# A hybrid encoder trunk: sums of squares and the gate's sigmoid moved behind the probabilities in the last three steps of mixing

## The chip, the cores and the metric

One core of one Trainium2 chip runs the whole program. The metric is the device time of one execution in microseconds (us); the program is timed several times and the median is compared. A separate execution is taken with the hardware profiler, and all rows of the trace come from that one. The engines are TensorE (PE; its weight loads are PEld), VectorE (DVE), ScalarE (ACT), GpSimd (POOL) and SyncE (SP), which issues most transfers. Each works through its own queue and waits on semaphores that others raise.

## The reference

Two layers over 2048 tokens of width 1024. Each layer mixes the tokens and then applies a mixture of experts:

```python
for l in range(DEPTH):
    h = rms_norm(x, norm_mix[l])
    proj = jnp.einsum('bsd,de->bse', h, w_in[l])
    q_a, k_a, v_a, u_b, q_c, k_c, v_c, g_c = jnp.split(proj, IN_SPLITS, axis=-1)
    y_a = sliding_window_sink_attention(q_a, k_a, v_a, q_norm[l], k_norm[l], sinks[l])
    y_b = multiscale_pool(u_b, pool_w[l], pool_scale[l])
    y_c = retention(q_c, k_c, v_c, g_c, pos)
    mix = jnp.concatenate([y_a, y_b, y_c], axis=-1)
    x = x + jnp.einsum('bse,ed->bsd', mix, w_out[l])
    x = x + moe_ffn(rms_norm(x, norm_ffn[l]), router_w, router_b, w_gate[l], w_up[l], w_down[l])
```

The attention norms its queries and keys per head (`q = rms_norm(q.reshape(b, s, ATT_HEADS, HEAD_DIM), q_gain)`), takes a softmax over 128 keys and a sink, and multiplies the probabilities with the values. The retention ends in `return silu(g) * rms_norm(inner + cross)`. The experts are 32, of which each token takes two from one group.

## The kernel before

The tokens are 16 tiles of 128 rows. In each layer the mixing is a loop of 18 steps, unrolled, from 0 to 17. Step `s` has three parts: `front` (s < 16) prepares tile s, `back` (0 < s <= 16) does attention and retention of tile s-1, and `tail` (s > 1) routes tile s-2. Every engine has its own function `step` with these parts written out by hand in one order; the order of its instructions is that of the code, and no scheduler moves them. After the loop come the experts, a loop over 32 on TensorE.

In the steps 2 to 13 TensorE fills its gaps with the factored input projection of later tiles (`factor`, L1706). In steps 14 and 15 the filling is the projection of tile 15 (`whole`, L1677), and in step 16 only pieces of the output product (`project`, L1772) and the router.

A back step goes like this, with the lines of the kernel before:

- TensorE turns queries, keys and the rope rows (L1631, then `pe_qkrT`); VectorE copies the turned rope rows (L1287, `rT`), ScalarE the queries and keys.
- TensorE makes the attention scores (L1860) and the retention scores (L1869, L1873), and raises `pe_scores`.
- VectorE masks the retention scores (L1299, waits `pe_scores`), takes the maxima of the attention scores (L1309), and raises `neg_max`.
- ScalarE takes the exponentials with those maxima (L950, L952), and raises `exp_done`.
- VectorE turns h of an earlier tile for the router (L1265), makes the gate's sigmoid (L1329, a reciprocal L1331, L1333; waits `exp_gate`), and then the probabilities (L1336 waits `exp_done`, L1338, L1340; `probs_ready`).
- VectorE scales queries and keys of the next tile (`qk_scaled`, L1214, L1217), updates the state (L1347, L1349, `kvd_read`), norms the retention (L1355 and the lines of `rstd`) and writes `z` (L1359, `z_ready`). GpSimd multiplies `z` with the gate (L721).
- TensorE turns the probabilities (L1631), fills once more, and multiplies them with the values (L1933), which waits for `pT_ready`, `vw_ready` and `z_ready`: its result goes to the bank that VectorE reads for `z`. Then it turns the gated retention, and makes the output product (L1772).
- VectorE routes a tile (L1414 to L1457) and adds the residual (`add_x`, L1255); ScalarE squares the new row, VectorE norms it (`norm_2`), and the next step's rope copy follows in VectorE's queue.

In step 16 TensorE turns h of tile 14 (`h2T_turn`, L1758) before the probabilities; it waits for `kvd_read`.

`qk_sums` computes the factor by which `qk_scaled` scales: squares (L1206), their sums (L1208) and a reciprocal root by Newton's steps (`rstd`, L1113 to L1129). It needs columns of the projection that are ready a step before.

Of the kernel before, what the change touches and what calls it, by code (L numbers as in the profile page):

```python
# [23 lines left out]
TILES = SEQ // P  # L24
# [3 lines left out]
QW, KVW, UW, RW = 512, 128, 256, 256  # L28
# [3 lines left out]
RV0, RG0 = RQ0 + 2 * RW, RQ0 + 3 * RW  # L32
# [34 lines left out]
ALU = mybir.AluOpType  # L67
# [98 lines left out]
def program(nc, x, small, w_in, w_out, w_gate, w_up, w_down, consts_d, rot_d, pads_d, out):  # L166
# [6 lines left out]
    with ExitStack() as ctx:  # L173
# [3 lines left out]
        def sem(name):  # L177
            return ctx.enter_context(nc.semaphore(name))
# [44 lines left out]
        def part(phase, n):  # L223
            at = used[phase]
            used[phase] = at + n
            assert used[phase] <= ARENA, used
            return arena[:, at:at + n]
# [28 lines left out]
        eg, sg = part("mix", 256), part("mix", 256)  # L256
# [59 lines left out]
        exp_gate, silu_ready, yc_ready = sem("exp_gate"), sem("silu_ready"), sem("yc_ready")  # L316
# [81 lines left out]
        def wait_columns(wait, l, t, n):  # L398

            s = t - 2 + t % 2 + n // 2  # L400
            if t < WHOLE or t == TILES - 1:
                wait(act_out, whole_out(l, t, n))
            elif t % 2:
                wait(*((act_out, act_of(l, s, 3)) if n % 2 else (dve_out, dve_of(l, s, 0))))
            else:
                wait(dve_out, dve_of(l, s, 1 if n % 2 else 2))

        def rows_of(t):

            return proj[0 if t == TILES - 1 else t % 4]  # L410
# [686 lines left out]
        def _(e):  # L1097
            v = nc.vector
# [10 lines left out]
            def rstd(dst, src, n):  # L1109

                w = dst.shape[1]
                val, y, t, half = newton[:, 0:w], newton[:, 16:16 + w], newton[:, 32:32 + w], newton[:, 15:16]
                v.tensor_scalar(val, src, 1.0 / n, EPS, ALU.mult, ALU.add)  # L1113
                e.drain()
                v.tensor_scalar(t.bitcast(I32), val.bitcast(I32), 1, None, ALU.logical_shift_right)
                if w == 1:
                    v.tensor_scalar(half, val, -0.5, None, ALU.mult)
                e.drain()
                v.tensor_scalar(y.bitcast(I32), t.bitcast(I32), -1.0, float(0x5f3759df), ALU.mult, ALU.add)
                e.drain()  # L1120
                for k in range(3):
                    if w == 1:
                        v.scalar_tensor_tensor(out=t, in0=y, scalar=y, in1=half, op0=ALU.mult, op1=ALU.mult)
                    else:
                        v.tensor_tensor(t, y, y, ALU.mult)  # L1125
                        e.drain()
                        v.scalar_tensor_tensor(out=t, in0=t, scalar=-0.5, in1=val, op0=ALU.mult, op1=ALU.mult)  # L1127
                    e.drain()
                    v.scalar_tensor_tensor(out=dst if k == 2 else y, in0=t, scalar=1.5, in1=y, op0=ALU.add, op1=ALU.mult)  # L1129
                    e.drain()  # L1130

            def bc(ap, shape):
                return ap.to_broadcast(shape)

            e.wait_ge(consts_full, 16)
            with e.Fori(0, DEPTH) as l:
# [65 lines left out]
                def qk_sums(s):  # L1202

                    wait_columns(e.wait_ge, l, s, 0)
                    wait_columns(e.wait_ge, l, s, 1)
                    v.tensor_tensor(sq, rows_of(s)[:, 0:640], rows_of(s)[:, 0:640], ALU.mult)  # L1206
                    e.drain()
                    v.tensor_reduce(stat[:, 52:62], sq.rearrange("p (h d) -> p h d", h=10), X, ALU.add)  # L1208
                    e.drain()
                    rstd(stat[:, 52:62], stat[:, 52:62], HD)  # L1210

                def qk_scaled(s):

                    v.tensor_tensor(qn.rearrange("p (h d) -> p h d", h=8), rows_of(s)[:, 0:512].rearrange("p (h d) -> p h d", h=8),  # L1214
                                    bc(stat[:, 52:60].unsqueeze(2), [P, 8, HD]), ALU.mult)
                    for k in range(2):
                        v.tensor_tensor(kn.rearrange("p (g k d) -> p g k d", g=2, k=2)[:, :, k],  # L1217
                                        rows_of(s)[:, 512:640].rearrange("p (h d) -> p h d", h=2),
                                        bc(stat[:, 60:62].unsqueeze(2), [P, 2, HD]), ALU.mult)
                    e.drain().then_inc(qk_ready, 1)  # L1220

                def norm_2(s, o):

                    t0 = l * TILES + s
                    e.wait_ge(sumsq_2, t0)
                    rstd(stat[:, 5:6], stat[:, 4:5], D)
                    v.tensor_scalar(stat[:, 1:2], stat[:, 5:6], -1.0, None, ALU.mult).then_inc(r2_ready, 1)
                    if s == TILES:
                        return
                    if isinstance(s, int) and s == 1:  # L1230
                        e.wait_ge(pad_rows, PAD_STORES * 16)
                    else:
                        e.wait_ge(h_stored, (t0 - 1) * 16)
                    v.tensor_scalar(h2n, xr[o], stat[:, 5:6], None, ALU.mult).then_inc(h2n_ready, 1)
# [22 lines left out]
                def step(s, b, front, back, tail):  # L1257
                    t0 = l * TILES + s
# [29 lines left out]
                    if s == TILES:  # L1288
                        add_x(TILES - 1, b, 0)
                        place(l, TILES - 1, o, bA)  # L1290
                    if front and back:
                        qk_sums(s)
                    if s in FACTORED:
                        finish_columns(s, 0)
# [22 lines left out]
                    if tail and s != TILES:  # L1317
                        if back:
                            h2T_in()
                        else:  # L1320
                            norm_2(TILES, 1 - TILES % 2)
                            e.wait_ge(pe_numbers, l + 1)
                            spot(0)
                    if s == TILES:
                        add_x(TILES - 1, b, 1)
                    if back:

                        e.wait_ge(exp_gate, t0)
                        v.tensor_scalar(eg, eg, 1.0, None, ALU.add)  # L1329
                        e.drain()  # L1330
                        v.reciprocal(eg, eg)  # L1331
                        e.drain()
                        v.tensor_tensor(sg, eg, rows_of(s - 1)[:, RG0:RG0 + RW], ALU.mult).then_inc(silu_ready, 1)  # L1333

                        e.wait_ge(exp_done, t0)
                        v.tensor_tensor(stat[:, 24:32], stat[:, 24:32], stat[:, 40:48], ALU.add)  # L1336
                        e.drain()
                        v.reciprocal(stat[:, 24:32], stat[:, 24:32])  # L1338
                        e.drain()
                        v.tensor_tensor(pr.rearrange("p a g n -> p (a g) n"), pr.rearrange("p a g n -> p (a g) n"),  # L1340
                                        bc(stat[:, 24:32].unsqueeze(2), [P, 8, P]), ALU.mult).then_inc(probs_ready, 1)
                    if front and back:
                        qk_scaled(s)
                    if back:
# [115 lines left out]
                def place(l, s, b, bank=bE):  # L1460

                    t0 = l * TILES + s

                    def pay_in():

                        e.wait_ge(slots_free, t0 - 1)
                        v.tensor_scalar(pay[b][:, :].bitcast(F32).rearrange("p (k c) -> p k c", k=2)[:, :, 1], stat[:, 6:8],
                                        stat[:, 3:4], None, ALU.mult)
                        v.tensor_copy(pay[b][:, :].rearrange("p (k c) -> p k c", k=2)[:, :, 0], tok[:, :])
                        e.drain()  # L1470

                    if s <= TILES:
                        pay_in()
                    e.wait_ge(pe_rank, t0 - 1)
                    v.tensor_tensor(slots, bank[:, 384:416], base[:, :], ALU.add)
                    e.drain()
                    if s == TILES + 1:
                        spot(1)
                    v.tensor_tensor(base[:, :], bank[:, 416:448], base[:, :], ALU.add)
                    v.tensor_tensor_reduce(junk, oh1, slots, 1.0, 0.0, ALU.mult, ALU.add, slotf[:, 0:1])  # L1480
                    e.drain()
                    v.tensor_tensor_reduce(junk, oh2, slots, 1.0, 0.0, ALU.mult, ALU.add, slotf[:, 1:2])
                    e.drain().then_inc(rank_read, 1)
                    if s > TILES:
                        weigh_experts()
                        pay_in()
                    v.tensor_copy(sloti[b][:, :], slotf).then_inc(slots_ready, 1)  # L1487
                    v.tensor_scalar(tok[:, :], tok[:, :], float(4 * P), None, ALU.add)
# [598 lines left out]
```

## Time and profile before

| what | value |
|---|---|
| median of 3 runs | 3119.93 us (3119.26 to 3121.33) |
| the profiled execution, its span | 3121.26 us, 3119.40 us |
| TensorE busy | 3062.1 us (98%) |
| VectorE busy | 1561.3 us (50%) |
| ScalarE busy | 604.4 us (19%) |
| GpSimd busy | 1048.0 us (34%) |
| steps 14 to 17 and the start of the experts, first layer | from about 690 to 819 us |
| the same, second layer | from about 2248 to 2376 us |

Busy times are of the whole span; in the mixing steps VectorE is busy for most of the time, in the experts little. The chain that ended last is 77% TensorE and 13% VectorE. The granted clock of TensorE reads 1.00 at its upper level (2.4 GHz) and 0.50 at its lower (1.2 GHz).

### The profile page before, as it was taken

The page shows a single profiled execution, that of the slowest core. Times are in us where ns is not written, and L with a number is a line of the kernel's source. Part 1 is how long each engine was busy: PE and PEld are TensorE (multiplying, and loading weights), DVE is VectorE, ACT ScalarE, POOL GpSimd, SP SyncE. Part 2 cuts the span into 40 slices and gives each one's busy share as a digit, 9 for nine tenths or more (in the row PEclk, how much of TensorE's full clock was granted, in tenths as well). Part 3 has the DMA queues.
Part 4 walks back from the last instruction along what each step waited for, and adds up shares of the span by engine and source line. Part 5 has one row for each costly group of instructions (what it writes and reads, how often), then busy time and mean ns, then how long its engine had stood idle before and what let it go on. Part 6 is the DMA issues. An engine that isn't in the chain of part 4 may idle for free.

```text
span 3119.4 us, 56002 instructions
## 1 busy us (share of the span) xinstructions
PE 3062.1 (98%) x18204; PEld 2184.6 (70%) x18204; DVE 1561.3 (50%) x4620; ACT 604.4 (19%) x1902; POOL 1048.0 (34%) x1250
## 2 busy tenths in 40 slices
PE   9999999999899999999999999999988999999998
PEld 4554555555699999888755555555547999998886
DVE  5688888877422222211156888888773222222111
ACT  1222222222111111111113223222221111111111
POOL 0132132133255556432202222221332555564322
PEclk9999999999999999999999999999999999999999
DMA  8756656652789999999865566566527899999996
GB/s 308 263 186 235 237 182 240 237 183 96 268 283 306 316 320 350 344 349 352 310 232 191 183 226 245 181 233 238 185 106 265 278 304 317 320 350 345 345 355 217
DMA packets 248192, 817.18 MB, mean 262 GB/s; under 512 B 68016, under 2 KB 121264, under 8 KB 188720
## 3 DMA queue, kind: packets, MB, share of 16 engines
q1 hardware_dynamic: 201776, 735.73, 63.6%
q0 software_dynamic: 46112, 77.70, 10.7%
q8 instruction: 154, 2.52, 0.3%
q14 instruction: 150, 1.23, 0.1%
HBM read 718.87 MB, written 95.56 MB: 261 GB/s over the span
## 4 chain that ended last, share of the span: by engine, by line
PE 77%; DVE 13%; DVEq 4%; issue 3%; DMA 2%; POOL 0%; ACT 0%; SPq 0%; ACTq 0%; POOLq 0%
PE bank L2006 31%; PE bank L1706 12%; PE bank L2046 9%; PE bank L1772 8%; PE bank L2036 6%; PE bank L1677 6%; PE bank L1631 1%; DVE newton L1125 1%; DVE newton L1127 1%; PE bank L1899 1%; PE bank L1860 1%; DVE newton L1129 1%; DVE arena L1152 1%; PE bank L1933 1%; DVE arena L1331 1%
## 5 line engine op out<-in xcount | busy, mean ns | idle before, releaser
L2006 PEld LDWEIGHTS bank<-arena,wts 128*128 128x128 f32 x8192 | 988.3, 192 | 22.2 <-issue 22.2
L2006 PE MATMUL bank<-arena,wts 128*128 128x128 f32 (+7 forms) x8192 | 992.4, 283 | 7.9 <-DVE arena L1585 7.2
L1706 PE MATMUL bank<-wts 128*128 128x512 f32 x1056 | 473.8, 599 | 3.8 <-DVE arena L1200 0.9
L1608 DVE TENSOR_TENSOR arena<-arena,bank 128x128 f32<-128x128 f32 (+6 forms) x64 | 19.2, 300 | 904.4 <-ACT arena L1086 904.4
L1772 PE MATMUL bank<-wts,arena 128*128 128x512 f32 x1024 | 456.1, 598 | 1.6 <-ACT arena L1024 1.6
L1706 PEld LDWEIGHTS bank<-wts 128*128 128x128 f32 x1056 | 193.8, 190 | 230.0 <-issue 214.8
L825 POOL DMA_INDIRECT arena<-hrows,arena x288 | 293.2, 1018 | 167.8 <-issue 154.2
L1772 PEld LDWEIGHTS bank<-wts,arena 128*128 128x128 f32 x1024 | 189.2, 190 | 215.4 <-issue 212.8
L721 POOL TENSOR_TENSOR arena<-arena 128x256 f32<-128x256 f32 x32 | 23.1, 721 | 830.5 <-DVEq L1361 830.5
L850 POOL DMA_INDIRECT out<-arena x176 | 275.1, 1563 | 56.1 <-issue 51.2
L2046 PE MATMUL bank<-arena,wts 128*128 128x135 f32 (+6 forms) x2176 | 280.0, 289 | 0.0
L2046 PEld LDWEIGHTS bank<-arena,wts 128*128 128x128 f32 x2176 | 276.6, 190 | 0.0
L1677 PE MATMUL bank<-wts,arena 128*128 128x512 f32 x512 | 227.9, 598 | 0.9 <-DVEq L1164 0.9
L2036 PE MATMUL bank<-wts,arena 128*128 128x512 f32 x480 | 211.0, 592 | 0.0
L805 POOL TENSOR_TENSOR arena<-tab,quarter 128x5 int32<-128x5 int32 (+2 forms) x62 | 20.0, 323 | 471.3 <-DMA out<-arena 426.9
L1677 PEld LDWEIGHTS bank<-wts,arena 128*128 128x128 f32 x512 | 95.8, 192 | 110.8 <-issue 109.2
L1086 ACT ACTIVATE arena<-bank 128x256 f32<-128x256 f32 (+6 forms) x64 | 25.7, 402 | 695.9 <-PE bank L2006 695.9
L2036 PEld LDWEIGHTS bank<-wts,arena 128*128 128x128 f32 x480 | 88.9, 190 | 100.4 <-issue 100.4
L1582 DVE STREAM_TRANSPOSE arena<-arena 128x256 f32<-128x256 f32 x288 | 128.1, 445 | 28.7 <-DMA arena<-hrows,arena 9.7
L1078 ACT ACTIVATE arena<-arena,tab 128x256 f32<-128x256 f32 x176 | 73.9, 495 | 324.1 <-DVEq L1597 324.1
L1706 PE MATMUL bank<-wts,arena 128*128 128x512 f32 x288 | 128.3, 595 | 0.0
L787 POOL DMA_INDIRECT table<-pay,sloti x64 | 63.8, 997 | 189.8 <-DVE sloti L1487 178.2
(259 smaller groups left out, 3265.0 us busy)
## 6 DMA issues: line engine op xcount, KB each, us to landing
wts<-in_w_gate SPq DMA_DIRECT2D x128, 1024.0 KB, 10.2
wts<-in_w_up SPq DMA_DIRECT2D x128, 1024.0 KB, 13.4
wts<-in_w_down SPq DMA_DIRECT2D x128, 1024.0 KB, 17.3
wts<-wt SPq DMA_DIRECT2D x96, 1024.0 KB, 6.7
wts<-in_w_in SPq DMA_DIRECT2D x88, 1024.0 KB, 8.3
hrows<-arena SPq DMA_DIRECT2D x36, 512.0 KB, 7.5
out<-arena SPq DMA_DIRECT2D x36, 512.0 KB, 3.8
wt<-arena SPq DMA_DIRECT2D x16, 1024.0 KB, 4.1
```

The costliest lines, as they stand in the source:

```text
L787: e.indirect_dma_start(table, bass.IndirectOffsetOnAxis(ap=sloti[b][:, k:k + 1].bitcast(U32), axis=0), pay[b][:, 2 * k:2 * k + 2], None).t ...
L825: e.indirect_dma_start(xg[b][:, g * PIECE:(g + 1) * PIECE], None, hpieces, bass.IndirectOffsetOnAxis(ap=piece[:, i, g:g + 1].bitcast(U32), ...
L850: e.indirect_dma_start(opieces, bass.IndirectOffsetOnAxis(ap=piece[:, i, g:g + 1].bitcast(U32), axis=0), ysb[b][:, g * PIECE:(g + 1) * PIE ...
L1078: a(y, y, ACT.Copy, scale=tab[:, i, g, 1:2].bitcast(F32)).then_inc(y_scaled, 1)
L1125: v.tensor_tensor(t, y, y, ALU.mult)
L1582: v.transpose(windows(xT_all[b], g * step, DC, 32 * GMAX, 32), x_piece)
L1677: i = mm(bIP[n % 2][:, :], hT[:, d], weights, start=(d == 0), stop=(d == DC - 1))
L1706: i = mm(bIP[j in (1, 3, 6)][:, :], own[:, d], ring[k % SLOTS][:, d], start=(d == 0 and j in (0, 1, 3)), stop=(d == 3), skip_group_check=True)
L1772: i = mm(bIP[k][:, :], dT[o][:, d - 4] if d in (4, 5) else mixT[:, d], wout[:, d, 512 * k:512 * k + 512], start=(n == 0), stop=(n == DC - 1))
L2006: return mm(gu_at(f, k, w), lhs, xT[:, d, 0:w], start=start, stop=(d == DC - 1), skip_group_check=True)
L2036: j = mm((bF, bIP0)[k][:, :], hTm[:, f, 0:w], columns[:, 2 * k:2 * k + 2], start=(f == 0), stop=(f == FC - 1))
L2046: j = mm(dst, lhs, hTm[:, f, 0:w], start=(f == 0 and d % 3 == 0), stop=(f == FC - 1), skip_group_check=True)
```

## The change

`qk_sums(s)` moves in steps 14 and 15 from in front of the masking of the retention scores to behind the probabilities, directly in front of `qk_scaled(s)`. The sigmoid becomes a function `silu`, called in steps 14, 15 and 16 behind the probabilities instead of in front of them. Steps 1 to 13 stay.

```diff
+                def silu(s):
+                    e.wait_ge(exp_gate, l * TILES + s)
+                    v.tensor_scalar(eg, eg, 1.0, None, ALU.add)
+                    e.drain()
+                    v.reciprocal(eg, eg)
+                    e.drain()
+                    v.tensor_tensor(sg, eg, rows_of(s - 1)[:, RG0:RG0 + RW], ALU.mult).then_inc(silu_ready, 1)
...
-                    if front and back:
+                    if front and back and s < TILES - 2:
                         qk_sums(s)
...
                     if back:
-                        e.wait_ge(exp_gate, t0)
-                        v.tensor_scalar(eg, eg, 1.0, None, ALU.add)
-                        e.drain()
-                        v.reciprocal(eg, eg)
-                        e.drain()
-                        v.tensor_tensor(sg, eg, rows_of(s - 1)[:, RG0:RG0 + RW], ALU.mult).then_inc(silu_ready, 1)
+                        if s < TILES - 2:
+                            silu(s)
                         e.wait_ge(exp_done, t0)
...
                                         bc(stat[:, 24:32].unsqueeze(2), [P, 8, P]), ALU.mult).then_inc(probs_ready, 1)
+                        if s >= TILES - 2:
+                            silu(s)
+                    if front and back and s >= TILES - 2:
+                        qk_sums(s)
                     if front and back:
                         qk_scaled(s)
```

VectorE's queue in step 14 of the kernel before, from the rope copy to the start of the sums' reciprocal root; `arena` is the working memory, `bank` a bank of PSUM, `stat` and `newton` hold statistics, and a semaphore that is waited for stands in brackets:

```order
L1287 COPY arena<-bank 128x512 [waits pe_qkrT]
L406 REGISTER_ALU
L406 REGISTER_ALU [waits dve_out]
L1206 TENSOR_TENSOR arena<-arena 128x640 [waits dve_out]
L1208 TENSOR_REDUCE stat<-arena 128x10
L1113 TENSOR_SCALAR newton<-stat 128x10
```

The same queue further on, from the last maxima to the scaling of the queries:

```order
L1315 TENSOR_TENSOR stat<-par,stat 128x8
L1264 ISA
L1265 STREAM_TRANSPOSE wts<-wts 128x4x8x32 [waits hq_full]
L1329 TENSOR_SCALAR arena<-arena 128x256 [waits exp_gate]
L1331 RECIPROCAL arena<-arena 128x256
L1333 TENSOR_TENSOR arena<-arena 128x256
L1336 TENSOR_TENSOR stat<-stat 128x8 [waits exp_done]
L1338 RECIPROCAL stat<-stat 128x8
L1340 TENSOR_TENSOR arena<-arena,stat 128x1024
L1214 TENSOR_TENSOR arena<-arena,stat 128x512
```

VectorE's queue in step 14 of the changed kernel, whose lines are numbered anew (L1296 is the rope copy, L1308 the masking, L1341 the first of the probabilities, L1225 the first of the sigmoid):

```order
L1296 COPY arena<-bank 128x512 [waits pe_qkrT]
L1308 TENSOR_TENSOR arena<-bank,cst 128x2x128 [waits pe_scores]
...
L1274 STREAM_TRANSPOSE wts<-wts 128x4x8x32 [waits hq_full]
L1341 TENSOR_TENSOR stat<-stat 128x8 [waits exp_done]
L1343 RECIPROCAL stat<-stat 128x8
L1345 TENSOR_TENSOR arena<-arena,stat 128x1024
L1225 TENSOR_SCALAR arena<-arena 128x256 [waits exp_gate]
L1227 RECIPROCAL arena<-arena 128x256
L1229 TENSOR_TENSOR arena<-arena 128x256
L406 REGISTER_ALU
L406 REGISTER_ALU [waits dve_out]
L1206 TENSOR_TENSOR arena<-arena 128x640 [waits dve_out]
```

The wait for the scores now stands right behind the rope copy, the wait for the exponentials right behind the router's transpose, and the sigmoid and the sums behind the probabilities. The scaling, the state and `z` follow the sums as before.

VectorE's queue in step 16, before and then changed, from the first of sigmoid or probabilities to the reading of the state (L1347, now L1356):

```order
L1329 TENSOR_SCALAR arena<-arena 128x256 [waits exp_gate]
L1331 RECIPROCAL arena<-arena 128x256
L1333 TENSOR_TENSOR arena<-arena 128x256
L1336 TENSOR_TENSOR stat<-stat 128x8 [waits exp_done]
L1338 RECIPROCAL stat<-stat 128x8
L1340 TENSOR_TENSOR arena<-arena,stat 128x1024
L1347 TENSOR_TENSOR arena<-bank,arena 128x128 [waits pe_ykv]
```

In the changed kernel:

```order
L1341 TENSOR_TENSOR stat<-stat 128x8 [waits exp_done]
L1343 RECIPROCAL stat<-stat 128x8
L1345 TENSOR_TENSOR arena<-arena,stat 128x1024
L1225 TENSOR_SCALAR arena<-arena 128x256 [waits exp_gate]
L1227 RECIPROCAL arena<-arena 128x256
L1229 TENSOR_TENSOR arena<-arena 128x256
L1356 TENSOR_TENSOR arena<-bank,arena 128x128 [waits pe_ykv]
```

The three instructions of the sigmoid have changed places with the three of the probabilities; nothing else moved.

## Rows read from the trace of the kernel before

**Rows 1.** TensorE's waits, whole run: waiter <- releaser, us in total, times, longest us

```profile
PE bank L2006 <- DVE arena L1585: 7.2, 2, 3.7
PE bank L1631 <- DVE arena L1340: 6.9, 4, 1.7
...
PE bank L1783 <- DVEq L1269: 3.0, 4, 0.9
...
PE bank L1933 <- DVEq L1361: 2.4, 2, 1.2
```

**Rows 2.** VectorE's timeline, steps 14 to 16: start us, us, engine, line, operation [idle before]

```profile
696.34 0.81 DVE L1206 TENSOR_TENSOR arena<-arena 128x640 f32<-128x640 f32 x1
...
701.07 0.76 DVE L1299 TENSOR_TENSOR arena<-bank,cst 128x256 f32<-128x256 f32 x2
...
705.71 0.29 DVE L1329 TENSOR_SCALAR arena<-arena 128x256 f32<-128x256 f32 x1
...
708.26 0.16 DVE L1336 TENSOR_TENSOR stat<-stat 128x8 f32<-128x8 f32 x1
...
709.91 0.69 DVE L1214 TENSOR_TENSOR arena<-arena,stat 128x512 f32<-128x512 f32 x1
...
711.12 0.29 DVE L1347 TENSOR_TENSOR arena<-bank,arena 128x128 f32<-128x128 f32 x1
...
715.11 0.49 DVE L1359 TENSOR_TENSOR arena<-bank,stat 128x128 f32<-128x128 f32 x2
...
731.81 0.69 DVE L1255 TENSOR_TENSOR arena<-arena,bank 128x512 f32<-128x512 f32 x1 [1.49 <-PE bank L1772]
...
755.90 0.49 DVE L1359 TENSOR_TENSOR arena<-bank,stat 128x128 f32<-128x128 f32 x2
...
776.43 0.29 DVE L1329 TENSOR_SCALAR arena<-arena 128x256 f32<-128x256 f32 x1
...
780.62 0.28 DVE L1347 TENSOR_TENSOR arena<-bank,arena 128x128 f32<-128x128 f32 x1
...
2272.98 0.49 DVE L1359 TENSOR_TENSOR arena<-bank,stat 128x128 f32<-128x128 f32 x2
```

**Rows 3.** ScalarE's timeline, first and last exponential of step 14, last of step 16

```profile
704.21 0.37 ACT L950 ACTIVATE arena<-bank,stat 128x128 f32<-128x128 f32 x1 [10.26 <-DVEq L1316]
...
706.96 0.24 ACT L952 ACTIVATE stat<-stat 128x8 f32<-128x8 f32 x1
...
777.76 0.24 ACT L952 ACTIVATE stat<-stat 128x8 f32<-128x8 f32 x1
```

**Rows 4.** TensorE's timeline, steps 14 to 16 of layer one, step 14 of layer two

```profile
697.09 0.59 PE L1873 MATMUL bank<-arena 64*128 64x64 f32 x8
...
710.05 1.97 PE L1631 MATMUL bank<-cst,arena 128*128 128x128 f32 x8 [1.73 <-DVE arena L1340]
...
716.13 1.09 PE L1933 MATMUL bank<-arena 128*64 128x128 f32 x16
...
756.97 1.09 PE L1933 MATMUL bank<-arena 128*64 128x128 f32 x16
...
781.08 1.95 PE L1758 MATMUL bank<-cst,arena 128*32 128x128 f32 x64 [0.38 <-DVEq L1348]
...
2273.64 1.09 PE L1933 MATMUL bank<-arena 128*64 128x128 f32 x16 [1.20 <-DVEq L1361]
```

**Rows 5.** Five stretches: length, PE busy (instructions), PEclk, DMA share, GB/s

```profile
709.00:715.00 6.00, 4.95 (x14) 0.72 0.00 0
750.00:756.00 6.00, 5.17 (x14) 0.72 0.00 0
843.00:849.00 6.00, 5.68 (x29) 0.72 0.96 347
2400.00:2410.00 10.00, 9.37 (x46) 0.68 0.95 343
2266.00:2276.00 10.00, 7.08 (x39) 1.00 0.25 77
```

## The prediction

> **What bounds the kernel now.** I began with the table of TensorE's waits over the whole run [rows 1], because TensorE is busy for 98% of the span (the table above) and only a stall of it, or a slower clock, can move the end much. The table says that it stands still for 6.9 us in all, four times, for the probabilities (L1340), and for 3.0 us, four times, for the transpose that the router reads (L1269). The reader should also see the fourth row: twice 1.2 us for the drain behind L1359, that is, for `z`, the normed retention rows. That row decides this case.
>
> Then I read VectorE's timeline through steps 14 to 16 [rows 2]. In step 14 of the first layer its instructions follow each other from 696.34 to 715.60 (L1359 starts at 715.11 and takes 0.49) almost without a gap: the work in front of `z` is VectorE's own, in program order, and its length sets when `z` is there. ScalarE's timeline [rows 3] gives the other partner: its exponentials begin at 704.21, right behind VectorE's maxima, and end at 707.20. Last came TensorE's timeline [rows 4]. Its product of the probabilities with the values (L1933) waits in the code for `pT_ready`, `vw_ready` and `z_ready`. In the second layer it waited 1.20 us for `z`; in the first, where the clock had fallen (below), it began at 716.13, 0.53 us after `z`. In the second layer the step from the end of `z` to L1933 is 2273.64 - (2272.98 + 0.49) = 0.17 us, so in the first only 0.36 us were to spare in step 14 and 756.97 - (755.90 + 0.49 + 0.17) = 0.41 us in step 15. So in these steps two of TensorE's stalls are for the probabilities and the router, but the stretch ends with `z`, and what counts is when VectorE has `z`.
>
> **The change part by part.** No instruction is added or dropped; VectorE's queue is sorted anew. It works strictly in that order, so whatever stands behind a waiting instruction waits too.
>
> The sums of squares go from in front of L1299 to behind the probabilities (steps 14 and 15). They took 701.07 - 696.34 = 4.73 us [rows 2]. L1299 waits for the scores, which TensorE ends at 697.09 + 0.59 = 697.68 [rows 4]. Until now the sums covered that wait. Without them VectorE has nothing to do from about 696.34 to 697.7: a hole of 1.35 us that was not there. The maxima behind it come 3.37 us sooner.
>
> The sigmoid goes behind the probabilities. It took 708.26 - 705.71 = 2.55 us [rows 2] and lay beside ScalarE's exponentials, which end 707.20 - 701.07 = 6.13 us after L1299 starts [rows 3]. VectorE is through with the maxima and the router's transpose 705.71 - 701.07 = 4.64 us after that start, and now meets L1336, which waits for the exponentials: a second hole of 6.13 - 4.64 = 1.5 us.
>
> Behind this wait VectorE still has everything in front of `z`: probabilities (709.91 - 708.26 = 1.65), sigmoid 2.55, sums 4.73, scaling (711.12 - 709.91 = 1.21), state, norm and `z` (715.60 - 711.12 = 4.48). From 703.85 that is 14.6 us, so `z` at 718.45 instead of 715.60: 2.85 us later, which is the sum of the two holes. Queued behind it are the router's choice and the placing, 2.85 us later as well; they had 1.49 us of air before the residual's second half (L1255 at 731.81 waits that long for TensorE [rows 2]), and TensorE's own delay below leaves most of it, so they don't become the bound. GpSimd's gating waits for `z` and moves with it.
>
> TensorE gets the probabilities about 4.4 us sooner, loses its waits for them and for the router, and is done with its filling matmuls sooner; but then it stands before L1933 until `z` plus 0.17. Its delay is 2.85 - 0.36 = 2.5 and 2.85 - 0.41 = 2.45 us in the first layer and 2.85 twice in the second, which had no slack: 10.65 us. Bounds for one step: there is a gap of 0.43 us of no named cause between the maxima in the one step 14 that I read closely; if it is gone the delay is 2.5, and if the rope rows or a load collided too, I see nothing that would add more than another such gap, 3.3. So 9.3 to 12.4 for the four.
>
> In step 16 there are no sums; only the sigmoid moves. The exponentials end at 777.76 + 0.24 = 778.00 [rows 3]. The sigmoid began at 776.43 and covered that wait; L1347 followed at 780.62 [rows 2]. Now: wait to 778.05, probabilities 1.65, sigmoid 2.55, L1347 at 782.25, 1.63 us later. TensorE's h transposes (L1758) already wait 0.38 us for exactly that drain [rows 4], so the whole 1.63 is paid; the transposes of the probabilities stand behind them in TensorE's queue and can't use theirs being early. Two layers: 3.3 us.
>
> Waits together: 10.65 + 3.3 = 13.95 us.
>
> The clock is the last term. TensorE did 716.13 - 710.05 = 6.08 us of work, partly at half clock, between the probabilities and L1933 [rows 4]. In the changed order it stops for L1933 no later than 710.05 - 1.73 + 6.08 = 714.4 and starts at 718.45 + 0.17: a pause of at least 4.2 us, nearer 6 once its other wait is gone and that work is done at the full clock. The longest pause in the mixing-to-expert part was 3.5 to 3.7 us, once per layer in front of L2006 [rows 1], and both times the granted clock behind it went to the lower level: means of 0.72 over 6 us and 0.68 over 10 us [rows 5]. The shorter pauses (1.73 us, with 0.9 or 0.6 before) took it down in both such steps of the first layer and in none of the second, where the row reads 1.00 [rows 5]. What a fall costs, as clock missing while TensorE worked: 0.28 x 6 = 1.7 us in three places and 0.32 x 10, less 0.3 before it resumed, = 2.9 in the fourth; mean 2.0. Behind L1933 TensorE's work is the path (its output product, then the residual, the norm, the next step), so I charge 2.0 four times: 8.0 us, with 0 and 4 x 2.9 = 11.6 as ends. The slack of the first layer counted above was itself eaten by such a fall, which is why it is only 0.36.
>
> The Trainium skill ("TensorE: Matmul & The Clock Gate", Part 1 on the clock gate) says that half clock is the array's resting state, that activity lifts it, and that an idle stretch lets it drop back. The trace agrees, with 0.72 and 0.68 behind the two longest pauses. By that rule the sum is 21.95; if the clock held as in the second layer's row of 1.00, it would be 13.95.
>
> Sum: 13.95 + 8.0 = 21.95 us. The profiled execution took 3121.26 us (span 3119.40 and 1.86 around it), which would become 3143.2. It lies 1.33 above the median of the runs shown, 3119.93; carried to that, 3141.9.
>
> **The rivals.**
> A. The same holes, but the clock holds: 3119.93 + 13.95 = 3133.9. For it: the second layer's 1.00 after 1.73 and 1.20 us of waiting. Against it: the new pauses are two and a half to three and a half times as long.
> B. The same, and the clock also falls in step 16, where TensorE's pause before L1758 grows from 0.38 to 2.0 us, and stays down as long as in the longest case: 13.95 + 11.6 + 2 x 2.0 = 29.6, so 3149.5.
> C. It gets faster: the stalls for the probabilities and for the router go, 6.9 + 3.0 = 9.9 us [rows 1], and nothing takes their place: 3110.0. It decides if `z` has at least 2.85 us of slack, or if L1933's wait is put down to `z` wrongly and it was for the copies of the probabilities. Against it: the 1.20 us of rows 4 name the drain behind `z`, and in the first layer the slack is 0.36 and 0.41. The Trainium skill ("Perfetto Trace Analysis", Optimization Strategy) advises to find what TensorE waits for and to make that start sooner or end faster. Followed for the largest row of these steps alone, it gives this rival; the trace shows that here a second wait stands right behind the first.
> D. Gains and losses cancel, because a later stage swallows the delay: 3119.9. In step 17 and the hand-over to the experts I find only chains (residual, norm, router, slots, table, gather) that start from what is late, so I see no place for it.
>
> **How the numbers follow.** Forecast 0.58, A 0.20, B 0.13, C 0.04, D 0.05. Predicted is 3141.9. The range must reach A's lower end (9.3 + 3.3 = 12.6, 3132.5) and B; I take 3131 to 3150, which leaves out C, D and little else. About 0.2%, 6 us, can be told from no change: faster C, 0.04; within, D and a sliver, 0.05; slower the rest, 0.91.
>
> **What would show it.** In the profile after: VectorE idle about 1.35 us before the line that waits for the scores and 1.5 us before the one that waits for the exponentials, in steps 14 and 15; TensorE's wait for the probabilities nearly gone, shrunk to what the pooling input's copy leaves; in its place four waits of 4 to 6 us before the values product, for the drain behind `z`; a granted clock of about 0.7 in the stretch behind each; step 16 longer by 1.6 us, with TensorE waiting some 2 us before L1758's counterpart. I am wrong if the values product waits less than 3 us, or if `z` comes no later after the scores than the 17.9 us of now; and the clock term is wrong if these stretches show 1.00.

## The result

| | before | changed |
|---|---|---|
| median (lowest to highest, runs) | 3120.70 us (3119.26 to 3122.55, 8) | 3146.59 us (3141.65 to 3149.58, 8) |
| ratio to before, 95% interval | | 1.0082 [1.0071, 1.0093] |
| profiled execution (span) | 3121.26 us (3119.4) | 3144.44 us (3142.6) |
| mean granted clock of TensorE | 0.996 | 0.991 |
| TensorE busy | 3062.1 us | 3067.8 us |
| VectorE busy | 1561.3 us | 1560.4 us |

The changed kernel is 25.9 us slower. VectorE does the same work in the same busy time. TensorE is busy for 5.7 us longer with the same instructions, and stands still for longer.

TensorE's waits over the whole run, the view of [rows 1], in the changed kernel (L1942 is the old L1933, L1640 the old L1631, and further down L1767 the old L1758 and L1781 the old L1772):

```profile
PE bank L1942 <- DVEq L1370: 24.3, 4, 6.2
...
PE bank L1640 <- ACT arena L1002: 5.1, 6, 0.9
```

The two rows at which a reader would have aimed, 6.9 us for the probabilities and 3.0 us for the router's transpose, are gone. In front of the transposes a shorter wait for ScalarE's copy of the pooling input is left (the second row shown, 1.7 us in all before). In the place of the two stands one row of 24.3 us: four waits of about 6 us before the product with the values, for the drain behind `z`.

VectorE's timeline of step 14 in the first layer, the view of [rows 2]:

```profile
697.42 0.76 DVE L1308 TENSOR_TENSOR arena<-bank,cst 128x256 f32<-128x256 f32 x2 [1.29 <-PE bank L1882]
...
703.23 0.17 DVE L1341 TENSOR_TENSOR stat<-stat 128x8 f32<-128x8 f32 x1 [1.65 <-ACT stat L952]
...
707.44 0.82 DVE L1206 TENSOR_TENSOR arena<-arena 128x640 f32<-128x640 f32 x1
...
710.33 0.17 DVE L1125 TENSOR_TENSOR newton<-newton 128x10 f32<-128x10 f32 x1 [0.43 <-issue]
...
712.53 0.69 DVE L1214 TENSOR_TENSOR arena<-arena,stat 128x512 f32<-128x512 f32 x1
...
717.74 0.49 DVE L1368 TENSOR_TENSOR arena<-bank,stat 128x128 f32<-128x128 f32 x2
```

The first two brackets show the two holes: 1.29 us in front of the line that waits for the scores, 1.65 us in front of the line that waits for the exponentials. Behind them everything follows almost without a gap until `z`. The exception is the third bracket, 0.43 us of no named cause inside the sums; the gap of the same size that stood between the maxima before is not there any more. ScalarE's first exponential, the view of [rows 3], now starts at

```profile
700.20 0.37 ACT L950 ACTIVATE arena<-bank,stat 128x128 f32<-128x128 f32 x1 [6.55 <-DVEq L1325]
...
702.96 0.24 ACT L952 ACTIVATE stat<-stat 128x8 f32<-128x8 f32 x1
```

and the last ends at 703.20, 4.00 us sooner than before (the step itself starts 0.30 us sooner in this trace, so 3.70 of them are the change's). That was of no use. TensorE's timeline, the view of [rows 4], with the first transposes of steps 14, 15 and 16 (the x10 rows), by which I measure the steps:

```profile
690.18 1.25 PE L1640 MATMUL bank<-cst,arena 128*128 128x128 f32 x10
...
696.79 0.59 PE L1882 MATMUL bank<-arena 64*128 64x64 f32 x8
...
707.66 1.07 PE L1640 MATMUL bank<-cst,arena 128*128 128x128 f32 x8 [0.86 <-ACT arena L1002]
...
718.40 1.98 PE L1942 MATMUL bank<-arena 128*64 128x128 f32 x16 [6.24 <-DVEq L1370]
...
735.88 1.25 PE L1640 MATMUL bank<-cst,arena 128*128 128x128 f32 x10
...
763.74 1.97 PE L1942 MATMUL bank<-arena 128*64 128x128 f32 x16 [5.89 <-DVEq L1370]
...
773.79 1.29 PE L1640 MATMUL bank<-cst,arena 128*128 128x128 f32 x10
...
790.98 1.95 PE L1767 MATMUL bank<-cst,arena 128*32 128x128 f32 x64 [1.99 <-DVEq L1357]
...
797.42 5.40 PE L1781 MATMUL bank<-wts,arena 128*128 128x512 f32 x8 [0.80 <-ACT arena L1024]
...
2286.71 1.97 PE L1942 MATMUL bank<-arena 128*64 128x128 f32 x16 [6.25 <-DVEq L1370]
...
2360.64 3.34 PE L1767 MATMUL bank<-cst,arena 128*32 128x128 f32 x64 [1.99 <-DVEq L1357]
...
2394.78 3.42 PE L1996 MATMUL bank<-arena 128*128 128x128 f32 x16 [1.04 <-DVE arena L1508]
```

The product with the values takes 1.97 us each time instead of the 1.09 us of [rows 4]: TensorE comes out of the wait at the lower clock. The granted clock behind the four waits, and at one place behind the wait of step 16 in the first layer (columns as in [rows 5], here with all engines between length and PEclk):

```profile
718.00:724.00 6.00, 5.60 (x24) 3.55 (x25) 5.43 (x16) 0.98 (x2) 5.01 (x7) 0.62 0.18 75
763.00:769.00 6.00, 5.26 (x24) 3.38 (x25) 5.36 (x16) 0.98 (x2) 4.90 (x7) 0.67 0.00 1
2286.00:2292.00 6.00, 5.29 (x22) 3.44 (x23) 5.39 (x15) 0.98 (x2) 4.93 (x7) 0.50 0.21 89
2332.00:2338.00 6.00, 5.04 (x23) 3.23 (x24) 5.31 (x16) 0.98 (x2) 4.68 (x7) 0.57 0.00 1
797.79:800.79 3.00, 3.00 (x5) 1.05 (x4) 1.61 (x6) 0.00 (x0) 0.39 (x1) 0.50 1.04 355
```

For the steps before, the same x10 rows and two matmuls of step 16 stand in the trace of the kernel before at:

```profile
690.48 1.25 PE L1631 MATMUL bank<-cst,arena 128*128 128x128 f32 x10
...
731.61 1.25 PE L1631 MATMUL bank<-cst,arena 128*128 128x128 f32 x10
...
765.50 1.29 PE L1631 MATMUL bank<-cst,arena 128*128 128x128 f32 x10
...
787.52 3.70 PE L1772 MATMUL bank<-wts,arena 128*128 128x512 f32 x8 [0.80 <-ACT arena L1024]
```

Each step splits at the product with the values. What lies in front of it grew by the wait; what lies behind grew, with the same work, by the clock. In the first layer's step 14 the product began 716.13 - 690.48 = 25.65 us into the step before, and 718.40 - 690.18 = 28.22 us now; the step took 731.61 - 690.48 = 41.13 us and now takes 735.88 - 690.18 = 45.70 us. Read in the same way everywhere, for the experiments too:

| growth against before, us | wait, four steps 14 and 15 | clock behind it | together | step 16 to the end of mixing, layers 1 and 2 |
|---|---|---|---|---|
| changed kernel | 2.57 + 2.50 + 2.94 + 2.91 = 10.9 | 2.00 + 1.52 + 2.90 + 1.98 = 8.4 | 19.3 | 3.3 and 4.2 |
| sums alone | 4.7 | 10.3 | 15.0 | -0.1 and 1.5 |
| sigmoid alone (14, 15) | 5.3 | 10.7 | 16.0 | 0.0 and 1.5 |
| sigmoid alone (16) | | | 0.6 | 1.6 and 1.6 |
| changed, clock held | 10.9 | 0.0 | 10.9 | 3.2 and 1.6 |

These add up to 26.8 us for the changed kernel. Its profiled span grew by 23.2. The missing 3.6 us lie in stretches that no edit touches. The longest, from the end of mixing in the first layer to step 14 of the second, took 1430.7 us before, 1429.2 us now, and between 1427.9 and 1435.8 us in the eight experiments' profiles, so differences of that size there say nothing of the change.

Each row is read from one execution, the profiled one, and is no median. With the sums alone the row adds up to 16.4 us where the medians grew by 10.5, and with the sigmoid of steps 14 and 15 alone to 17.5 where they grew by 14.3. The single waits of a row agree to 0.5 us, while its single falls cost from 1.5 to 2.9 us in the changed kernel; it is the clock column that one execution can't fix.

### The profile page after: what moved, and what is told of

The parts are those of the page before. It is cut to its first block, busy times and chain, and to the rows that moved or that the text cites. A ratio compares the mean times of both kernels' runs of the same rounds, so it can differ in the third digit from the quotient of the medians.

```text
span 3142.6 us, 56002 instructions
## 1 busy us (share of the span) xinstructions
PE 3067.8 (98%) x18204; PEld 2188.2 (70%) x18204; DVE 1560.4 (50%) x4620; ACT 605.6 (19%) x1902; POOL 1046.8 (33%) x1250
## 4 chain that ended last, share of the span: by engine, by line
PE 76%; DVE 13%; DVEq 4%; issue 3%; DMA 2%; ACT 1%; POOL 0%; SPq 0%; ACTq 0%; POOLq 0%
PE bank L2015 30%; PE bank L1715 12%; PE bank L2055 9%; PE bank L1781 8%; PE bank L2045 6%; PE bank L1686 5%; PE bank L1640 1%; DVE newton L1125 1%; DVE newton L1127 1%; PE bank L1908 1%; PE bank L1942 1%; PE bank L1869 1%; DVE newton L1129 1%; DVE arena L1152 1%; DVE arena L1227 1%
## 5 line engine op out<-in xcount | busy, mean ns | idle before, releaser
L1781 PE MATMUL bank<-wts,arena 128*128 128x512 f32 x1024 | 461.8, 604 | 1.6 <-ACT arena L1024 1.6
L1781 PEld LDWEIGHTS bank<-wts,arena 128*128 128x128 f32 x1024 | 191.7, 193 | 219.0 <-issue 216.4
## 6 DMA issues: line engine op xcount, KB each, us to landing
wts<-in_w_gate SPq DMA_DIRECT2D x128, 1024.0 KB, 10.5
wts<-in_w_up SPq DMA_DIRECT2D x128, 1024.0 KB, 13.4
```

Of the source, the lines that this page charges most:

```text
L1781: i = mm(bIP[k][:, :], dT[o][:, d - 4] if d in (4, 5) else mixT[:, d], wout[:, d, 512 * k:512 * k + 512], start=(n == 0), stop=(n == DC - 1))
```

## The experiments

My theory at this point was that each of the two moves opens one hole in VectorE's queue, that `z` and so the product with the values come later by the sum of the holes, and that the pause then costs TensorE's clock as well. The rivals were that only one of the two moves does the harm, that the clock would have fallen anyway, or that the pile of work in front of `z`, and not the holes, is all there is to it.

**One part of the change alone.** First the sums, with the sigmoid back in front of the probabilities in all steps (against the changed kernel):

```
-                        if s < TILES - 2:
-                            silu(s)
+                        silu(s)
...
-                        if s >= TILES - 2:
-                            silu(s)
```

> Only the sums of squares stand behind the probabilities in steps 14 and 15; the sigmoid is back in front of them in all steps. Theory (holes in VectorE's queue in front of z): the hole before the scores stays, 1.3 us, the one before the exponentials is filled by the sigmoid. z comes 1.35 us later than before, TensorE 1.0 later in each of the two steps of the first layer and 1.35 in the second: 4.7 us. Its pause before the values product is still some 5 us, so the clock falls four times, 2.1 us each as in the changed kernel: 8.4. Together about 13 us over before (3134). Rival (the sums' move is the whole loss, the sigmoid is hidden): the changed kernel's loss in steps 14 and 15, 19.3 us (3140). Rival (only the probabilities' place counts for TensorE): no slower than before, 3121 or less.

Measured: 3131.16 us (3129.45 to 3134.53, 5 runs) beside 3120.68 for before, ratio 1.0034 [1.0021, 1.0048]: 10.5 us over before, where I expected 13. Its TensorE, step 14 of the first layer:

```profile
690.03 1.25 PE L1637 MATMUL bank<-cst,arena 128*128 128x128 f32 x10
...
716.70 1.97 PE L1939 MATMUL bank<-arena 128*64 128x128 f32 x16 [4.69 <-DVEq L1367]
```

Second the sigmoid of steps 14 and 15 alone, with the sums in front as before:

```
-                    if front and back and s < TILES - 2:
+                    if front and back:
                         qk_sums(s)
...
-                        if s < TILES - 2:
+                        if s not in (TILES - 2, TILES - 1):
                             silu(s)
...
-                        if s >= TILES - 2:
+                        if s in (TILES - 2, TILES - 1):
                             silu(s)
-                    if front and back and s >= TILES - 2:
-                        qk_sums(s)
```

> Only the sigmoid of steps 14 and 15 stands behind the probabilities; the sums are in front of the scores again and the sigmoid of step 16 in its old place. Theory: one hole of 1.5 us before the exponentials, z 1.5 later, TensorE 1.2 later in the steps of the first layer and 1.5 in the second, 5.4 us; the pause before the values product is 3.5 to 4 us, so the clock falls too, with up to 8 us: 5.4 to 13.4, 3130 if the clock falls in two places. Rival (the sigmoid is hidden behind the exponentials and costs nothing): within 1 us of before. Rival (the probabilities gate): faster by up to 4 us, since they come about 1 us sooner.

Measured: 3134.93 us (3131.45 to 3137.30, 5 runs), ratio 1.0047 [1.0033, 1.0061]. That is 14.3 us over before, above the 13.4 at which my expectation ended.

```profile
716.88 1.97 PE L1940 MATMUL bank<-arena 128*64 128x128 f32 x16 [3.73 <-DVEq L1368]
```

In front of the probabilities' transposes a wait of 0.72 us is left here, so the pause itself is shorter than with the sums alone.

Third the sigmoid of step 16 alone: the same edit with `s != TILES` and `s == TILES`.

> Only the sigmoid of step 16 stands behind the probabilities. Theory: TensorE waits 2.0 instead of 0.4 us for the drain behind the state before it turns h, 1.6 us in each layer, 3.3; if the clock falls behind that pause as it did in the changed kernel, 1.6 more per layer, 6.5 in all (3127). If the falls in step 16 only come because of the longer pauses of step 15 ahead of them, 3.3 (3124). Rival (step 16 has slack): 3121.

Measured: 3124.34 us (3120.20 to 3126.27, 11 runs), ratio 1.0011 [1.0002, 1.0020].

```profile
782.33 1.95 PE L1765 MATMUL bank<-cst,arena 128*32 128x128 f32 x64 [1.98 <-DVEq L1355]
...
788.78 3.70 PE L1779 MATMUL bank<-wts,arena 128*128 128x512 f32 x8 [0.81 <-ACT arena L1024]
```

What follows: both moves do harm, each by its own hole. In the second layer, which had no slack, the sums alone make the product 1.36 us later and the sigmoid alone 1.51 us; together that is 2.87, and the whole change made it 2.94 and 2.91. So the holes add. The clock does not, in these profiles: with either move alone it shows 10.3 or 10.7 us, with both together 8.4. A pause of 3.7 or 4.7 us already takes the clock down. Whether the longer pause of both together costs more is not shown, because the medians order the three the other way: what they grew by beyond the waits is 10.5 - 4.7 = 5.8 us for the sums, 14.3 - 5.3 = 9.0 for the sigmoid, and 25.9 - 10.9 - 3.2 = 11.8 for the whole change (3.2 are the waits of step 16, and step 16's clock is in the 11.8). Step 16 costs its two waits of 1.6 us and, when it is changed alone, no clock in the profiled execution: the matmuls behind its pause take 3.70 us as before. The 0.6 us of its four steps are not the edit's: in the second layer the clock fell in front of the product (granted clock 0.72 over 2310 to 2316 us), as it had before only in the first.

**The clock held.** To have the waits without the fall, TensorE gets independent products to do while it waits for `z` in steps 14 and 15. They start when its own filling work is over:

```
                     fill(6)
+                    if s in (TILES - 2, TILES - 1):
+                        e.wait_ge(act_out, whole_out(l, TILES - 1, 2 * (s - TILES + 2)))
+                        idle_products(44)
                     if back:
                         e.wait_ge(pT_ready, t0)
```

> The changed kernel with 44 matmuls whose result nobody reads behind the last filling of steps 14 and 15, some 5.4 us of the pause of 5.9 to 6.2. The waits for z stay as they are. Theory: the granted clock stays at its upper level behind the values product of those steps, and the 8.4 us that I read as the price of its four falls go: 3138 instead of 3146.6; step 16 as in the changed kernel. Rival (the falls cost nothing, since what follows waits for VectorE anyway): 3146. Rival (the matmuls are in the way): slower than 3147.

Measured: 3151.85 us (3148.18 to 3154.74, 4 runs), ratio 1.0099 [1.0084, 1.0114], a miss of my own sizing. TensorE's timeline and the clock behind the product (721 to 727 us):

```profile
711.23 9.99 PE L1645 MATMUL bank<-cst 128*128 128x128 f32 x88
721.14 1.09 PE L1945 MATMUL bank<-arena 128*64 128x128 f32 x16
```

```profile
721.00:727.00 6.00, 6.00 (x31) 3.25 (x31) 4.91 (x21) 0.87 (x2) 4.28 (x10) 1.00 0.02 4
```

The 44 products took 9.99 us, 0.227 us each (the trace shows each as two matmuls, hence x88; my 5.4 us counted one), and outlasted the pause: the product came 3.5 us later than in the changed kernel and its wait for `z` had vanished under them. But the clock was held, so the same was run again with `idle_products(24)`.

> The kernel with spare matmuls once more, with 24 instead of 44 of them: each took 0.227 us in the first try, so 24 fill 5.4 of the pause of 5.9 to 6.2 us and end before z. Theory: the four waits for z stay with their ends where they are in the changed kernel (28.2 and 27.9 us after the first transposes of the step), the clock stays up behind them, and the 8.4 us of the four falls go: 3138. Rival (what follows the values product waits for VectorE, so the clock costs nothing): 3146.

Measured: 3138.44 us (3136.35 to 3139.77, 5 runs) beside 3121.78 for before, ratio 1.0050 [1.0037, 1.0063].

```profile
691.91 1.25 PE L1640 MATMUL bank<-cst,arena 128*128 128x128 f32 x10
...
713.73 5.52 PE L1645 MATMUL bank<-cst 128*128 128x128 f32 x48
...
720.13 1.09 PE L1945 MATMUL bank<-arena 128*64 128x128 f32 x16 [0.88 <-DVEq L1370]
...
735.61 1.25 PE L1640 MATMUL bank<-cst,arena 128*128 128x128 f32 x10
```

```profile
720.00:726.00 6.00, 5.87 (x29) 3.25 (x30) 5.41 (x15) 0.87 (x2) 5.10 (x8) 1.00 0.11 45
```

The product begins 720.13 - 691.91 = 28.22 us into the step, exactly where it began in the changed kernel, so `z` is no sooner. But it takes 1.09 us instead of 1.98, the granted clock behind it is 1.00 instead of 0.62, and what lies behind it is as long as it was before the change (15.48 us). All four steps give 10.9 us of waits and no clock. Against before, the medians say 16.7 us here and 25.9 us for the changed kernel: the clock was worth about 9 us. By the table it is 11.1 in these two profiles, 8.4 in the four steps and 2.7 in step 16, where no product was added and the falls of the second layer did not come. With the same waits the time differs, so the clock is a price of its own, not another face of the wait.

**The pile in front of `z`.** Is VectorE's work in front of `z` really what sets the end of these stretches? This kernel is the changed one without the sums in steps 14 and 15:

```
-                    if front and back and s >= TILES - 2:
-                        qk_sums(s)
```

> The changed kernel without the sums of squares in steps 14 and 15: the factors of queries and keys for the last two tiles are left as an earlier step had them. Theory (VectorE's queue in front of z is the bound): z comes 4.7 us sooner, TensorE's pause before the values product shrinks from some 6 to 1.6 us, the product starts some 2 us sooner than in the kernel before, and no fall of the clock follows: steps 14 and 15 together 8 us shorter than before, step 16 up to 6.6 longer, in all 3116 to 3119. Rival (the product waits for something else, the bank or the copies of the probabilities, and z only happens to be late too): the pause stays and the time is still above 3140.

Measured: 3119.55 us (3114.40 to 3124.53, 12 runs), ratio 0.9992 [0.9983, 1.0000], half a microsecond above what I expected and hardly told from the kernel before.

```profile
690.86 1.25 PE L1638 MATMUL bank<-cst,arena 128*128 128x128 f32 x10
...
714.30 1.09 PE L1940 MATMUL bank<-arena 128*64 128x128 f32 x16 [1.46 <-DVEq L1368]
```

The product comes 23.44 us into the step: 4.8 us sooner than in the changed kernel, for the 712.53 - 707.44 = 5.1 us that the sums take there (the gap of 0.43 us is among them, and one of 0.41 turns up further on in this trace). TensorE still waits for `z`, and the clock behind the product stays up. The four steps become 7.5 us shorter than before the change, and step 16 gives 1.8 and 4.5 us of it back; there the clock fell in the second layer. So what is taken out of VectorE's queue in front of `z` the step gains nearly whole, as it had lost what was put in.

**The other way.** If VectorE's pile in front of `z` bounds the step, the sums belong earlier, not later. The sums of tile 14 need only that tile's own columns, so in this kernel (the kernel before the change with this edit alone) they go into step 13, in front of the last half of the residual:

```
-                    if front and back:
+                    if front and back and s != TILES - 2:
                         qk_sums(s)
...
+                        if s == TILES - 3:
+                            qk_sums(TILES - 2)
                         add_x(s, o, 1)
```

> The kernel before with one edit: the sums of squares of tile 14 stand in step 13, between the two halves of the residual, where VectorE waits 4.4 us for TensorE; the sigmoid is in its old place. Theory: the hole before the scores opens (1.3 us), but 4.7 us leave the queue in front of z, so z comes 3.4 us sooner in step 14 and the values product 3.7 (first layer) and 3.4 us (second); step 13 pays 0.3 in each layer: 6.4 us faster, 3114. Rival (VectorE is full, what leaves one step comes back as a wait at its end): 3120.

Measured: 3117.25 us (3113.61 to 3120.10, 11 runs), ratio 0.9982 [0.9973, 0.9991], between the 3114 of my theory and the 3120 of its rival.

```profile
690.87 1.26 PE L1633 MATMUL bank<-cst,arena 128*128 128x128 f32 x10
...
713.09 1.09 PE L1935 MATMUL bank<-arena 128*64 128x128 f32 x16
...
728.57 1.26 PE L1633 MATMUL bank<-cst,arena 128*128 128x128 f32 x10
...
747.79 1.85 PE L1633 MATMUL bank<-cst,arena 128*128 128x128 f32 x8 [1.73 <-DVE arena L1340]
```

Step 14 takes 37.70 us instead of 41.13 and 40.78; step 15, left as it was, keeps its 33.89 us and its fall in the first layer (the transposes take 1.85 us behind a wait of 1.73); in the second it takes 33.89 instead of 33.48, because there the clock falls now too. The four steps are 6.1 us shorter; the medians show 4.5. The last kernel treats step 15 as well: it squares tile 15 behind the choice of step 14 and adds up the squares behind that step's last residual, and only the root stays in step 15. Shown is what it has beyond the edit just made (`qk_squares` and `qk_reduce` are the two halves of the old `qk_sums` in front of the root):

```
                             choose()
+                            e.drain()
+                            qk_squares(TILES - 1)
...
                         add_x(s, o, 1)
+                        if s == TILES - 2:
+                            qk_reduce()
...
+                def qk_sums(s):
+
+                    if s != TILES - 1:
+                        qk_squares(s)
+                        qk_reduce()
                     rstd(stat[:, 52:62], stat[:, 52:62], HD)
```

> As the kernel before it in this list, and for tile 15 the squares stand in front of the last residual half of step 14 and their sums behind it, where VectorE waits about 1 us each time; the reciprocal root stays in step 15 in front of the scores. Theory: 1.8 us more leave the queue in front of z of step 15, both instructions lie in waits, and the values product comes 2.2 and 1.8 us sooner: 4 us on top, 10 faster than before, 3110. Rival (the two instructions delay the residual or the norm, which are the path): what is gained is paid there, 3114.

Measured: 3111.01 us (3108.40 to 3114.75, 5 runs), ratio 0.9964 [0.9951, 0.9977]. VectorE at the end of step 14, and TensorE in step 15:

```profile
727.88 0.82 DVE L1206 TENSOR_TENSOR arena<-arena 128x640 f32<-128x640 f32 x1 [0.26 <-issue]
728.85 0.69 DVE L1264 TENSOR_TENSOR arena<-arena,bank 128x512 f32<-128x512 f32 x1
729.45 0.81 DVE L1211 TENSOR_REDUCE stat<-arena 128x10 f32<-128x640 f32 x1
730.75 0.15 DVE L1113 TENSOR_SCALAR newton<-stat 128x1 f32<-128x1 f32 x1 [0.49 <-ACT arena L971]
```

```profile
728.56 1.25 PE L1646 MATMUL bank<-cst,arena 128*128 128x128 f32 x10
...
751.78 1.09 PE L1948 MATMUL bank<-arena 128*64 128x128 f32 x16 [1.17 <-DVEq L1370]
760.31 1.29 PE L1646 MATMUL bank<-cst,arena 128*128 128x128 f32 x10
```

The squares and the reduction lie on either side of the residual (L1264), in time in which VectorE used to wait: even behind them it waits 0.49 us for ScalarE. Step 15 falls to 31.75 us in both layers and its clock stays up. With the four steps 10.4 us shorter, this version is about 10.8 us faster than the kernel before and some 36 us faster than the changed one.

## Why the prediction was right

The prediction named the mechanism, and its steps stand one by one.

- The hole in front of the scores was forecast at 1.35 us and is 1.29; the one in front of the exponentials at 1.5 and is 1.65. `z` ends 718.23 - 697.38 = 20.85 us after the scores instead of 17.92, 2.93 us later, against 2.85 forecast, and the two holes add up to 2.94. The gap of 0.43 us of no named cause, for which the forecast allowed that it might go, changed its place: in step 14 of both layers it left the maxima and stands inside the sums, so for `z` it makes no difference.
- The waits in steps 14 and 15 were forecast at 10.65 us and are 10.9; the slack of 0.36 and 0.41 us in the first layer was there and was used up, as its two smaller terms show.
- TensorE's pauses were forecast at 4 to 6 us; they are 5.9 to 6.25, the upper end. Of its wait for the probabilities only 0.86 us for the pooling input's copy is left, as expected, and the filling behind it ran at the full clock.
- The clock term was forecast at four falls of 2.0 us, 8.0 us, and is 8.4 in the profile; single falls cost 1.5 to 2.9 us, and the granted clock behind them, forecast at about 0.7, is 0.50 to 0.67. That the sum comes so near is partly luck: four falls cost 10.3 and 10.7 in the profiles of the single moves. The clock-held kernel, with the same waits, has none of it in these steps. Rival A, in which the clock holds, gave 3133.9; the kernel in which I held it took 3138.4.
- VectorE's wait in step 16 was forecast at 1.63 us; L1767, which waits behind it, begins 790.98 - 773.79 = 17.19 us into the step instead of 781.08 - 765.50 = 15.58, and the step alone lost 1.6 us in each layer.

The term that was too small is the clock in step 16, which the forecast set at nothing and rival B at 2.0 us in each layer. In the changed kernel's profile the eight matmuls behind L1942 in layer 1 took 5.40 us instead of 3.70 (granted clock 0.50), and in layer 2 L1767 took 3.34 instead of 1.95, and later L1996 3.42 in place of 2.02: 1.7 and 2.8 us. With them the growth in mixing is 26.8 us instead of the 22 forecast, of which the untouched stretches gave 3.6 back in that profile. The result lies 4.7 us above the forecast and 2.9 below B.

Rival C, 3110, fell at the point that it named: `z` had next to no slack (0.41 us at most). Removing TensorE's largest row of waits in these steps only uncovered the next row, and made it the largest of the run. Rival D fell too: nothing behind the steps swallowed the delay.

What stays open is what takes the clock down in step 16. The longer pause of 1.98 to 1.99 us was followed by a fall in both layers of the changed kernel, in neither when step 16 was changed alone, in both with 44 products and in one of two with 24 in steps 14 and 15, where the clock had not fallen shortly before. Without the sums the pause is 2.27 and 2.28 us, and a fall followed in the second layer only. Nor is the longer pause needed: with the sums alone, where TensorE waits as before the change, the second layer fell too. There the eight matmuls that took 3.70 us before take:

```profile
2350.48 1.95 PE L1764 MATMUL bank<-cst,arena 128*32 128x128 f32 x64 [0.37 <-DVEq L1354]
...
2356.92 5.22 PE L1778 MATMUL bank<-wts,arena 128*128 128x512 f32 x8 [0.81 <-ACT arena L1024]
```

So of ten such steps with the longer pause six fell, and of ten without it two. These two are the second layers of the sums alone and of the sigmoid of steps 14 and 15 alone, both with a fall shortly before, in step 15; none fell in the kernel before and in the last two kernels. Neither the pause nor the fall before it decides alone.

The Trainium skill ("TensorE: Matmul & The Clock Gate", Part 1 on the clock gate) says that the same kernel shows different numbers of matmuls at the lower clock from one run to another; it says so of the start of a kernel. The mean granted clocks of the runs here vary too, and the times partly with them: with step 16 changed alone, the three runs at 0.994 took 3125.7 to 3126.3 us and the two at 0.997 took 3120.2 and 3122.5. The clock is not all of the spread, for the kernel before varied by 9.1 us in 23 runs at 0.995 to 0.996. No run here shows which stretch fell in a run that was not profiled, so the cause of the falls in step 16 stays open.

## What to carry to other kernels

Before taking away the largest wait of the busiest engine, follow the queue of the engine it waits for to the last result that this stretch needs from it. If that engine works in order, work that stands in front of a wait covers it; moved behind the wait, it leaves a hole and makes everything behind it later by the hole's size. Move such work into time in which its engine already waits, as the last two kernels do, and look for the second price: a pause of the matmul engine that became longer may cost its clock as well.

## What the runs showed of the hardware

I had not expected that pauses of 3.7 us would cost the clock as surely as those of 6: each of the four pauses of 3.7 us, of the four of 4.4 to 4.7 and of the four of about 6 was followed by a fall, which made the same work behind it 1.5 to 3.0 us longer. From one profile of each, no order by length can be read. Nor had I expected that products that nobody reads can pay: 24 of them in each of the four steps, 0.23 us each, made the changed kernel 8 to 9 us faster, because they kept the granted clock at 1.00 (2.4 GHz) where it had been 0.50 to 0.67.
